# Two-layer hybrid block: Hyena as two chains with semaphores and banks of their own, and the late modulation slots of layer 0 summed on VectorE during the input projection

## The edit

Hyena is split into two chains, `b` = 0 and 1: the two sequences in layer 0, the two channel halves of the one sequence in layer 1. Each chain has its own two banks for the spectrum, its own bank (4 or 7) for the inverse, and its own counts on semaphores that TensorE, ScalarE and VectorE wait for; of the eight phase ends one is left, and the one ahead of Hyena goes too. The 16 late modulation slots of layer 0 are no longer multiplied on TensorE. Their loads are put between those of the input projection, VectorE sums them between its convolutions, and TensorE folds the four parts in one step behind the first transposes of Hyena.

```diff
-        MODR_AT = WORK - 4 * 4 * P
+        first_acc, at = carve(at, 2, D_MODEL)
+        first_turn, at = carve(at, D_MODEL)
+        first_part, at = carve(at, MOD_GROUPS - MOD_FIRST, 2, QUAD)
...
-        ptmp, at = carve(at, N_TOK)
-        assert at <= MODR_AT
+        ptmp, at = carve(at, 2, N_TOK)
...
-        HY_PHASES = 8
+        HY_PHASES = 1
+        HY_INV = (4, 7)
...
-        S_LATE = EARLY + IN_SLOTS
         LATE = list(range(EARLY, MOD_SLOTS))
+        LATE_WITH = (0, 1, 1, 2, 1, 2, 2, 2, 2, 2, 1, 0)
+        assert sum(LATE_WITH) == len(LATE) and len(LATE_WITH) == IN_SLOTS
...
+        def late_mod_plan(j):
+            NEXT_SLOT[0, j] = len(plan)
+            plan.append((lambda s: mod_loads(0, j, s), (mod_used, LATE.index(j) + 1)))
+
+        def late_with(j):
+
+            first = sum(LATE_WITH[:j])
+            return LATE[first:first + LATE_WITH[j]]
...
-            if layer == 0:
-                plan += [mod_plan(j) for j in LATE]
+                if layer == 0:
+                    for m in late_with(j):
+                        late_mod_plan(m)
...
+        def hy_width(lo):
+            return (N_TOK - lo) // 2
+
+        def hy_cols(lo, b):
+
+            return slice(lo + b * hy_width(lo), lo + (b + 1) * hy_width(lo))
+
+        def hy_members(lo, b):
+
+            return [(1, b)] if lo else [(b, 0), (b, 1)]
+
+        def hy_no(layer, b, order=None):
+
+            return 2 * layer + b + 1 if order is None else 4 * layer + 2 * order + b + 1
+
+        def pair_of(ap, w):
+
+            return ap[:, 0:2 * w].rearrange("p (a n) -> p a n", a=2)
...
             def hyena(layer, lo):
-                for tt in range(2):
-                    for st_ in range(lo // SEQ, 2):
-                        for i in range(2):
-                            tok0 = st_ * SEQ + tt * P
-                            at = slice(st_ * SEQ + i * P, st_ * SEQ + (i + 1) * P)
-                            T.transpose(ps[tt][:, at], hy[:, i, tok0:tok0 + P], ident)
-                            T.transpose(ps[2 + tt][:, at], hy[:, 2 + i, tok0:tok0 + P], ident)
-                link.end_phase()
-                if layer == 0:
-                    late_slots(0, 2)
-                link.end_phase()
-                for order in range(2):
+                w = hy_width(lo)
+
+                def to_time(b):
+                    for st_, i in hy_members(lo, b):
+                        for tt in range(2):
+                            tok0, at = st_ * SEQ + tt * P, tt * w + (0 if lo else i * P)
+                            T.transpose(ps[2 * b][:, at:at + P], hy[:, i, tok0:tok0 + P], ident)
+                            last = T.transpose(ps[2 * b + 1][:, at:at + P], hy[:, 2 + i, tok0:tok0 + P], ident)
+                    last.then_inc(hy_turned, 1)
+
+                def spectrum(order, b):
+                    if order == 0:
+                        pe.wait_ge(ut_copied, hy_no(layer, b))
+                        pe.wait_ge(x1_copied, hy_no(layer, b))
+                    else:
+                        pe.wait_ge(ut_ready, hy_no(layer, b))
                     for f in range(2):
-                        for dst, tab in ((0, H_C), (2, H_S)):
+                        for dst, tab in ((0, H_C), (1, H_S)):
                             for t in range(2):
                                 c = tab + t * SEQ + f * P
-                                last = T.matmul(ps[dst + f][:, lo:N_TOK], hc[:, c:c + P], ut[:, t, lo:N_TOK],
-                                                start=(t == 0), stop=(t == 1))
-                        last.then_inc(freq_ready, 1)
-                    if layer == 0:
-                        late_slots(8 * order + 2 * (1 - order), 4)
-                    link.end_phase()
-                    for t in range(2):
-                        if order == 0:
-                            for n, (tab, src) in enumerate([(H_CT, pre), (H_ST, pim)]):
-                                for f in range(2):
-                                    c = tab + f * SEQ + t * P
-                                    T.matmul(ps[t][:, lo:N_TOK], hc[:, c:c + P], src[:, f, lo:N_TOK],
-                                             start=(n + f == 0), stop=(n + f == 2))
-                        else:
-                            for st_ in range(lo // SEQ, 2):
-                                for n, (tab, src) in enumerate([(H_CT, pre), (H_ST, pim)]):
-                                    for f in range(2):
-                                        c = st_ * SEQ + t * P
-                                        T.matmul(ps[t][:, st_ * SEQ:(st_ + 1) * SEQ], src[:, f, c:c + P],
-                                                 hc[:, tab + f * SEQ:tab + (f + 1) * SEQ],
-                                                 start=(n + f == 0), stop=(n + f == 2))
-                    link.end_phase()
-                    if layer == 0 and order == 0:
-                        late_slots(6, 2)
-                    link.end_phase()
+                                last = T.matmul(ps[2 * b + dst][:, f * w:(f + 1) * w], hc[:, c:c + P],
+                                                ut[:, t, hy_cols(lo, b)], start=(t == 0), stop=(t == 1))
+                    last.then_inc(freq_ready, 1)
+
+                def inverse(order, b):
+                    pe.wait_ge(prod_ready, hy_no(layer, b, order))
+                    terms = [(tab, src, f) for tab, src in ((H_CT, pre), (H_ST, pim)) for f in range(2)]
+                    if order == 0:
+                        for t in range(2):
+                            for n, (tab, src, f) in enumerate(terms):
+                                c = tab + f * SEQ + t * P
+                                last = T.matmul(ps[HY_INV[b]][:, t * w:(t + 1) * w], hc[:, c:c + P], src[:, f, hy_cols(lo, b)],
+                                                start=(n == 0), stop=(n == 3))
+                    else:
+                        for m, (st_, i) in enumerate(hy_members(lo, b)):
+                            for n, (tab, src, f) in enumerate(terms):
+                                c = st_ * SEQ + i * P
+                                last = T.matmul(ps[HY_INV[b]][:, m * SEQ:(m + 1) * SEQ], src[:, f, c:c + P],
+                                                hc[:, tab + f * SEQ:tab + (f + 1) * SEQ], start=(n == 0), stop=(n == 3))
+                    last.then_inc(inv_ready, 1)
+
+                pe.wait_ge(conv_done, (layer + 1) * read_before(0)[1])
+                pe.wait_ge(copy_done, (layer + 1) * read_before(len(in_tiles) + 1)[1])
+                to_time(0)
+                to_time(1)
+                if layer == 0:
+                    fold(first_part, MOD_GROUPS - MOD_FIRST, 0)
+                spectrum(0, 0)
+                spectrum(0, 1)
+                inverse(0, 0)
+                inverse(0, 1)
+                spectrum(1, 0)
+                spectrum(1, 1)
+                inverse(1, 0)
+                inverse(1, 1)
+                link.end_phase()
...
-                    late_slots(12, 4)
...
-                    if layer == 0 and it % 4 == 2 and it // 4 < MOD_GROUPS - MOD_FIRST:
-                        mod_sums([MOD_FIRST + it // 4], 5)
...
+                    s += 1 + (LATE_WITH[j] if layer == 0 else 0)
...
                 A.copy(modr(g), ps[mod_bank(g)][:, :]).then_inc(mod_copied, 1)
 
             def hyena(layer, lo):
-                link.end_phase()
-                for t in range(2):
-                    link(A.copy(ut[:, t, lo:N_TOK], ps[t][:, lo:N_TOK]))
-                link.end_phase()
-                for order in range(2):
-                    if layer == 0:
-                        copy_mod(2 + 2 * order)
-                    link.end_phase()
-                    link.end_phase()
-                    if layer == 0 and order == 0:
-                        copy_mod(3)
-                    link.end_phase()
+                w = hy_width(lo)
+                ac.wait_ge(filter_dve, (layer + 1) * FILTER_DVE)
+                for b in range(2):
+                    ac.wait_ge(hy_turned, hy_no(layer, b))
+                    A.copy(ut[:, :, hy_cols(lo, b)], pair_of(ps[2 * b], w)).then_inc(ut_copied, 1)
+                gate_scales(layer)
+                link.end_phase()
 
...
-            def next_mod_slot(j):
-
-                s_ = NEXT_SLOT[j]
+            def summed_slot(layer, j):
+
+                acc, group = (macc, j // MOD_DEPTH) if layer else (first_acc, j // MOD_DEPTH - MOD_FIRST)
+                s_ = NEXT_SLOT[layer, j]
                 ve.wait_ge(slot_full[s_ % RING], landed[s_])
                 for i in range(2):
                     k = j % MOD_DEPTH * 2 + i
@@ -2097,22 +2123,30 @@
                         if i:
                             ve.wait_ge(dve_chain, added - 1 + v)
                         if k:
-                            ins = V.scalar_tensor_tensor(out=macc[:, v, :], in0=deep(s_)[:, i, :], scalar=cs[:, k, v:v + 1],
```

(129 more changed lines are left out.)

19 lines of the change are left out of this document (4 added, 15 removed).

## What the kernel has to compute

```python
for layer in range(DEPTH):
    mod_x = jnp.split((silu_c @ w_mod[layer] + b_mod[layer])[:, None, :], N_MOD, axis=-1)
    mod_c = jnp.split(silu_cc @ w_mod[layer] + b_mod[layer], N_MOD, axis=-1)
    hx = modulate(rms_norm(x, norm_mix_g[layer]), mod_x[0], mod_x[1])
    ...                                   # input projection, attention, delta rule
    mix_x = jnp.concatenate([dn_x, hy_x, sw_x], axis=-1) @ w_out[layer]
    x = x + mod_x[2] * mix_x
    ...                                   # feed-forward with mod_x[3], [4], [5]

def bidir_long_conv(u, spec, skip):
    L = u.shape[1]
    U = jnp.fft.rfft(u, n=2 * L, axis=1)
    y = jnp.fft.irfft(U * spec[None], n=2 * L, axis=1)[:, :L]
    return y + skip.astype(jnp.float32) * u

def hyena_stream(p, conv_w, spec, skip):
    z = centred_depthwise_conv(p, conv_w).astype(jnp.float32)
    v, x1, x2 = jnp.split(z, 3, axis=-1)
    y = x1 * bidir_long_conv(v, spec[:, 0], skip[0])
    y = x2 * bidir_long_conv(y, spec[:, 1], skip[1])
    return y.astype(p.dtype)
```

## Baseline

| what | value |
|---|---|
| median of three runs | 2468.92 us (2454.41 to 2479.47) |
| the profiled execution's own time | 2455.0 us |
| its span in the trace | 2453.2 us |
| mean granted TensorE clock | 0.964 of full |
| TensorE (PE) busy | 2226.4 us, 91% |
| VectorE (DVE) busy | 728.3 us, 30% |
| ScalarE (ACT) busy | 300.0 us, 12% |

### Its profile

The page is one execution under the profiler, slowest core; times in us unless marked ns, Lnnn a source line. Parts: engine busy times, 40 slices in busy tenths (PEclk is TensorE's granted clock), DMA queues, the critical chain, the costliest instruction groups (busy, mean ns, idle before and its releaser), DMA issues. The chain is left out here.

```text
span 2453.2 us, 38054 instructions
## 1 busy us (share of the span) xinstructions
PE 2226.4 (91%) x16013; PEld 1337.4 (55%) x16014; DVE 728.3 (30%) x1535; ACT 300.0 (12%) x640; POOL 119.3 (5%) x138
## 2 busy tenths in 40 slices
PE   6999889889999999999688889889999878788997
PEld 4444468834444444447468763339993323324997
DVE  2423455513455555343456330101001101011001
ACT  2110251111000000211131120000000100000001
POOL 0000012112000000100022110000000000000000
PEclk8999998999999999999889889999999999999999
DMA  9323600014344344233000069999778999999850
GB/s 341 93 69 115 211 1 4 4 52 124 136 138 148 126 142 143 69 85 104 18 2 4 3 228 405 409 406 394 255 260 349 408 406 410 406 410 405 351 211 19
DMA packets 198910, 482.19 MB, mean 197 GB/s; under 512 B 34369, under 2 KB 87832, under 8 KB 198377
## 3 DMA queue, kind: packets, MB, share of 16 engines
q1 hardware_dynamic: 197737, 477.11, 52.7%
q0 software_dynamic: 1024, 2.89, 0.4%
HBM read 478.88 MB, written 1.05 MB: 196 GB/s over the span
## 5 line engine op out<-in xcount | busy, mean ns | idle before, releaser
L1295 PE MATMUL bank<-hT,ring 128*128 128x512 f32 x704 | 306.7, 597 | 3.4 <-ACT hT L1666 3.4
L1343 PE MATMUL bank<-hT,ring 128*128 128x512 f32 (+1 forms) x704 | 263.5, 535 | 0.0
L1295 PEld LDWEIGHTS bank<-hT,ring 128*128 128x128 f32 x704 | 134.5, 191 | 174.1 <-issue 172.2
L1343 PEld LDWEIGHTS bank<-hT,ring 128*128 128x128 f32 x704 | 133.3, 190 | 127.4 <-issue 122.6
L1441 PE MATMUL bank<-ring,work 128*64 128x512 f32 (+1 forms) x768 | 146.5, 529 | 23.7 <-DMA ring<-in_moe_w_gate 9.0
L1305 PE MATMUL bank<-work,ring 128*128 128x512 f32 x352 | 152.7, 592 | 0.0
L2598 DVE TENSOR_TENSOR work<-work,bank 128x512 f32<-128x512 f32 (+1 forms) x24 | 14.9, 622 | 437.6 <-PE bank L1441 437.6
L1441 PEld LDWEIGHTS bank<-ring,work 128*64 128x64 f32 x768 | 55.3, 139 | 111.8 <-issue 88.9
L1305 PEld LDWEIGHTS bank<-work,ring 128*128 128x128 f32 x352 | 66.9, 190 | 84.2 <-issue 68.6
L1450 PE MATMUL bank<-work,ring 128*128 128x144 f32 x832 | 109.0, 286 | 0.1
L1512 PE MATMUL bank<-ring,work 128*64 128x512 f32 x384 | 89.9, 599 | 18.3 <-DMA ring<-in_moe_w_down 18.3
(11 more groups left out here) (340 smaller groups left out, 2627.2 us busy)
## 6 DMA issues: line engine op xcount, KB each, us to landing
ring<-in_moe_w_down SPq DMA_DIRECT2D x128, 512.0 KB, 14.4
ring<-in_moe_w_gate SPq DMA_DIRECT2D x112, 512.0 KB, 14.2
ring<-in_w_mod SPq DMA_DIRECT2D x96, 512.0 KB, 5.1
ring<-in_moe_w_up SPq DMA_DIRECT2D x96, 512.0 KB, 14.3
work<-in_moe_w_up SPq DMA_DIRECT2D x96, 512.0 KB, 14.6
qz<-in_moe_w_gate SPq DMA_DIRECT2D x80, 512.0 KB, 14.2
work<-in_moe_w_down SPq DMA_DIRECT2D x64, 512.0 KB, 13.6
ring<-in_w_in SPq DMA_DIRECT2D x38, 512.0 KB, 5.3
```

Source lines behind the costliest of these rows:

```text
L1295: last = T.matmul(ps[2 * ft + which][:, lo:N_TOK], wide(sg + which)[:, k, ft * P:(ft + 1) * P], hT[:, k, lo:N_TOK], start=(k == 0), stop=( ...
L1343: last = T.matmul(ps[n % 4][:, t0:N_TOK], wide(s)[:, k, half * P:(half + 1) * P], hT[:, k, t0:N_TOK], start=(k == 0), stop=(k == KT - 1))
```

## Expected

The prediction took VectorE to bound layer 0's Hyena stage once split in two chains. Its terms, -12 - 6.4 - 2 - 1.5 + 2, were given as about -20 to -22 us: 2448 us, between 2433 and 2464.

## On the chip

Run time went down by 1.3%.

The changed kernel took 2425.88 us (median of four runs, 2424.16 to 2428.61); in the same comparison the kernel before took 2462.53 us. The ratio is given as 0.9869, 95% interval 0.9834 to 0.9905: faster by 1.3%. It isn't the plain quotient of these two medians, which is 0.985. The two profiled executions differ by 2453.2 - 2423.2 = 30.0 us, and what follows splits these 30 us.

A forecast was written before the change was run, and what follows sets the result against it.

The forecast's parts named there:

- two chains that overlap: In both layers' Hyena, TensorE works on one half while VectorE multiplies the other: 12 us less in layer 0, 6.4 in layer 1.
- the price of an order: Time of one Hyena order with two chains: 17 us in layer 0 and 10.7 us in layer 1.
- both products 8.8: VectorE's products of one order in layer 0's Hyena, both halves: 8.8 us, so 4.4 for a half.
- half an inverse 4.4: TensorE's inverse for one half in layer 0's Hyena: 4.4 us, the whole inverse having taken 8.83.
- VectorE now bounds it: In layer 0's Hyena VectorE becomes the limit, so the stage gets 12 us shorter and not half as long.
- What lies ahead of the first spectrum: Fewer phase ends ahead of both layers' Hyena stages give about 2 us.
- The late slots off TensorE: Late slots and their sums leaving TensorE give at most 1 to 2 us more, since most filled waits.
- VectorE in the projection: In the input projection VectorE is busy 155 of 171 us, ending level with TensorE or some 2 us late.
- the rival of a VectorE that ends 35 us late: Slots' loads or sums run late in the projection, Hyena starts 35 us later, kernel 2484 us; slower by over 1% 0.08.

## Looking back

### Why the prediction was wrong

The forecast was 2448 us with 2433 to 2464 as the range, a gain of 20 to 22 us; measured were 2425.88 us. The direction held, and so did the mechanism of two chains that overlap. Two steps failed: the time of an order (one pass through spectrum, products and inverse) was put too high, and the gain was taken off a base that was 13 us too high, which makes up the larger part of the miss.

**The main cause.** The two overlapping chains of Hyena made the kernel faster. In the traces the two Hyena stretches went from 52.1 to 33.6 and from 32.1 to 19.2 us, together 31.4 us where the whole trace became 30.0 us shorter. With the waits between spectra, products and inverses raised to the count of both chains, so that no engine worked on one chain while the other engine worked on the other, the kernel took 2457.79 us against 2455.86 of before (ratio 1.0002, 0.9984 to 1.0020). That run also took away a head start that the kernel before had, where VectorE began its products halfway through the spectrum; from the traces semaphores and unlinked products with that head start kept would have been worth an estimated 8 of the 30 us, and no run has that kernel. With the late slots moved and the old Hyena put back it took 2458.28 us (0.9997, 0.9978 to 1.0016).

**The step that failed: the price of an order.** The forecast was "a half spectrum 3.6, both products 8.8, half an inverse 4.4, and handovers of about 0.5", taken as 17 us in layer 0, and 10.7 in layer 1. (The terms add up to 17.3, so two orders would have saved 11 us and not 12.) Measured were 14.8 and 8.3. The form of the sum holds in size: a half spectrum 3.6, two times 3.7 of products and half an inverse of 3.7 are 14.7. Two of its terms were taken from a schedule that the change does away with:

- A product was priced with its wait for the one ahead of it. Unlinked, the products start 0.60 us apart instead of 0.72 in layer 0, and 0.33 instead of 0.46 in layer 1. Linking them again, with everything else as in the changed kernel, made each layer's stretch 2.5 us longer. The page "VectorE: DVE Perf Modes" of the Trainium skill, section "The DRAIN you can't avoid", has a measured case in which leaving the semaphores out between operations saved nothing; it also says that an operation that isn't held starts earlier. Here the measurement decides: leaving them out saved 0.12 us of each product.
- The inverse was priced at 8.83 us, that of layer 0's first order, which ran partly at the lower clock (granted 0.81 of full). The same trace has the second order's inverse at the full clock with 7.17 us, and in the changed kernel both take 7.5. The granted clock of the Hyena stretch is now 1.00, where it was 0.97 in layer 0 and 0.89 in layer 1. The Trainium skill, page "TensorE: Matmul & The Clock Gate", section "What's actually happening", has it that activity is what lifts the throttle; the traces agree, in that the clock was full throughout in the two stretches where TensorE hardly waited.

**"VectorE now bounds it".** With these two prices this part of the forecast fell as well. TensorE's matmuls, 7.17 and 7.49 us, fill 14.7 of the 14.8 us of layer 0's order, and it waits 0.3 us for the products. Only with the products linked again does TensorE wait for VectorE ahead of both half inverses, 1.0 and 0.6 us, and the order takes 16.0.

From the first spectrum to the rotation all this made -15.2 us in layer 0 (12 were forecast) and -10.7 in layer 1 (6.4).

**What lies ahead of the first spectrum.** "About 2 us" were forecast for the phase ends there. From gate sums to first spectrum, layer 0 went from 6.4 to 3.1 and layer 1 from 4.3 to 2.1 us, 5.5 in all. Most of that needs no overlap of the chains: with the waits raised to both chains the same part took 3.7 and 2.6 us. About 0.7 us of it in layer 0 are late slots, since with these moved and the old Hyena put back it took 5.7.

**The late slots off TensorE.** The forecast was 1 to 2 us of gain. Moved alone, they gave none: layer 0's Hyena took 52.7 us instead of 52.1, and its granted clock fell from 0.97 to 0.87. They had kept TensorE busy while VectorE multiplied. Beside two chains it would be different, since there is hardly a wait left to fill: the twelve slots inside layer 0's Hyena were 1.93 + 3.64 + 1.92 + 3.64 = 11.1 us of matmuls before, and an estimated 10 us of these (11.1 less the waits of 0.3 us that are left) would have been added to the stretch. No run kept them on TensorE there, so what the move is worth together with the chains isn't shown.

**VectorE in the projection.** 155 us of busy time were forecast and 146 measured; the late slots came to 95 us instead of 102. The stage kept its length (166.4 us), so the rival of a VectorE that ends 35 us late did not come near. VectorE's last reduction ended at 223.33 us, 1 us behind TensorE's start of the gate sums and beside its transposes, where 2 us of delay had been priced.

**What was not in the sum.** Attention and delta rule took 1.5 us more in layer 0 and 3.1 in layer 1. In layer 0 the late slots no longer fill the 5.6 us that TensorE waits behind the rotation, and the first score matmuls took 3.8 instead of 2.0 us; with five extra matmuls that nothing reads in that wait they took 2.0 again and the stretch was 3.6 us shorter. Since the same stretch took 226.2 to 229.0 us in four traces with the same code, how much of the 1.5 us is this clock stays open. For layer 1 the cause stays open too: with unchanged instructions that stretch took between 202.1 and 209.8 us in five traces.

**The base.** The sum was taken off 2468.92 us, a median of three runs. Its own profiled execution took 2455.0 us, and the nineteen runs beside the experiments had their median at 2455.86. From there the same gain gives about 2435 us, so 13 of the 22 us by which the forecast missed are the base. The other 9 are the balance of the terms above, the order of Hyena the largest of them.

### What to carry to other kernels

Where two engines hand a stage back and forth, cut the data in two and give each half its own banks and counts: with the semaphores and banks kept and the overlap taken out, the whole gain here was gone (2457.79 us against 2425.88). Taking work off the engine that waits gave nothing by itself (2458.28 us). When you price such a schedule, take each operation's time from a stretch where it neither waits for its forerunner nor follows an idle engine, for the change removes both. Then add up both engines, since the one that bounded the stage may no longer do so. Take a change off the profiled execution as well as off a median of three.

### What the runs showed of the hardware

- These VectorE products (tensor_tensor, f32), when each waits for the one ahead, start 0.12 to 0.13 us further apart than when most don't (0.72 against 0.60 us for 512 elements, 0.46 against 0.33 for 256).
- Work on TensorE that only fills a wait can pay for itself. Without late slots in the waits of 5.5 us ahead of them, layer 0's two inverses took 9.19 and 9.48 us instead of 8.83 and 7.17, in one trace of each kernel. With unused matmuls in the wait behind the rotation, the first score matmuls took 1.98 instead of 3.78 us in both layers.
- VectorE busy for 146 of 166 us beside loads of 174 GB/s left TensorE's matmuls as they were: median 592 ns before and after.
